# First layer's norm: factor by a ones product and ln/exp on ScalarE, gates of groups 0 and 1 by turns, x of group 1 earlier

## The chip, the cores and the metric

The kernel runs on all 8 cores of one Trainium2 chip. Each core computes 2,048 of the 16,384 output rows (and carries a halo of 128 rows on either side, so 2,304 rows in all). The metric is the time of the slowest core in device microseconds, the median of several runs. A core's engines are TensorE (PE), VectorE (DVE), ScalarE (ACT), GpSimd (POOL) and SyncE (SP), which here only issues DMAs.

## The reference, cut to what matters

```
def rms_norm(x, g):
    y = x * rsqrt(mean(x*x, axis=-1) + 1e-6)
    return y * g
# layer 0
h = rms_norm(x, norm_0)                                   # D = 1024 channels
a_u, a_v, a_gate, b_x, b_gate = split(h @ w_in_0)         # 5 x 1024 columns
yb = multiscale_pool_mixer(b_x, ...) * silu(b_gate)
ya = spatial_gating_mixer(a_u, a_v, ...) * silu(a_gate)
x = x + concat(ya, yb) @ w_out_0
# layer 1: rms_norm, windowed attention, silu gate, output product, residual; then a last rms_norm
```

The change touches only the first `rms_norm` and the product `silu(h @ b_gate)` that follows it.

## The kernel before, in words

Each engine has its own instruction list, written out by hand in program order; `Sched` adds a semaphore wait wherever an instruction reads or overwrites what another engine, or an earlier instruction, has written. Nothing is reordered: what stands later on an engine waits for what stands before it. `_waits` has one special rule: an instruction that reads a PSUM bank (its key begins with `pb`) also waits for every earlier reader of that bank, on its own engine too.

The first stage, up to about 112 us, works on x transposed (channels on partitions). The rows of a core are cut into five groups `j`: group 0 has 272 columns (256 of them for the gate), groups 1 to 4 have 512 each. x of a group arrives in four DMAs of two channel blocks (`xs1_0` to `xs1_3` for group 1), `kc` counts the eight channel blocks. For each group:

1. `n_sq` squares the eight blocks on ACT (`SQ`, `SA`, `SB`) and adds them up on DVE or POOL into `SA`.
2. `n_col` multiplies `SA` with a column of ones on PE (one column per 128 rows), DVE scales it (`R`), POOL raises it to the power -0.5, DVE writes a diagonal matrix `DG`.
3. `n_bc` multiplies ones with `DG` on PE, which gives the norm factor in a PSUM bank, the same on all partitions.
4. `n_h` makes `HT[j]`, eight DVE instructions, each x times the weight `G0C` times that PSUM bank.
5. `gate(j, c)` multiplies the weight `WBG[c]` with `HT[j]` on PE (eight matmuls), and ACT writes the SiLU of it to `YB`.

The main loop runs the gates in the order group 0 with c = 0 to 7, group 1, group 2 and so on; `plan` hangs the norm's steps of the next group behind gates of the current one. In group 4 the gates are interleaved with `fold`, which multiplies two weights into `WP`. The weights `WBG` are loaded by POOL's DMA queue (0 to 3 after the second piece of x of group 0 has landed, 4 to 7 after the second piece of group 1), x by SP's queue (group 1 after `WBG` 1 has landed). After this stage come the remaining products of layer 0, then layer 1; the change doesn't touch them.

Of the kernel before, what the change touches and what calls it, by code (L numbers as in the profile page):

```python
# [192 lines left out]
def build():  # L193
# [161 lines left out]
    def n_sq(j, kc):  # L355
        _, n, _ = GRP[j]
        x = xs(j)[:, kc, :]
        xk = xkey(j, kc // 2)
# [4 lines left out]
        if j >= 2 and kc == 4:
# [2 lines left out]
        sq, sqk = SQ[kc % 4], f'sq{kc % 4}'
# [1 line left out]
        if j >= 2 and kc > 4:
# [8 lines left out]

    def n_col(j):
        _, n, _ = GRP[j]
        sa, sak = SA[j % 2], f'sa{j % 2}'  # L380
        r4, r4k = R4[j % 2], f'r4_{j % 2}'
        pc, pck = next_pb()
        for b, m in blocks(n):
            S.mm(pc[0:m, b:b + 1], sa[:, 128 * b:128 * b + m], ONES[:, 0:1], True, True, [sak, 'ones'], [pck],
                 signal=(128 * b + m == n))
        full = n // 128
        S.ts('dve', r4[:, 0:full], pc[:, 0:full], 1.0 / D, EPS, ALU.mult, ALU.add, [pck], [r4k])
        if n % 128:
            m = n % 128
            S.ts('dve', r4[0:m, full:full + 1], pc[0:m, full:full + 1], 1.0 / D, EPS, ALU.mult, ALU.add, [pck], [r4k])  # L390
        nb = len(blocks(n))
        S.tt('pool', r4[:, 0:nb], r4[:, 0:nb], MHALF[:, 0:nb], ALU.pow, [r4k, 'mhalf'], [r4k])

        full = n // 128
        S.tt('dve', DG[:, 0:full * 128].rearrange("p (b q) -> p b q", b=full),
             IDF[:].unsqueeze(1).broadcast_to([128, full, 128]),
             r4[:, 0:full].unsqueeze(2).broadcast_to([128, full, 128]), ALU.mult, ['idf', r4k], ['dg'])
        if n % 128:
            m = n % 128
            S.ts('dve', DG[:, full * 128:n], IDF[:, 0:m], r4[:, full:full + 1], None, ALU.mult, None,  # L400
                 ['idf', r4k], ['dg'])
# [70 lines left out]
    S.wait_all('pool', ['xs1_1'])
    for c in range(4, 8):
        load_wbg(c)
    load_x(2, 'wbg5')
# [1 line left out]
    load_x(3, 'xs2_1')
    for j in range(5):
        for c in range(8):
            evac = gate(j, c)  # L480
            for fn in plan.get((j, c), ()):
                fn()
            evac()
            if (j, c) == (0, 7):
                load_x(4, 'xs0_1')
                S.dma('sp', BSC[:], d_bsc[:, :], writes=['bsc'], sem='c_bsc')
                S.dma('sp', EDGE[:], d_edge[:, :, :], writes=['edge'], sem='c_edge')
                S.dma('sp', BBC[:], d_bbc[:, :, :], writes=['bbc'], sem='c_bbc')
                S.dma('sp', GV[:], d_gv[:, :], writes=['gv'], sem='c_gv')
                S.dma('sp', ESK[:], d_sink[:, :], writes=['esk'], sem='c_esk')  # L490
            if (j, c) == (2, 3):
                S.wait_all('pool', ['xs1_1'])
                S.dma('pool', WG[:], d_wg[:, :, :, :], writes=['wg'], sem='c_wg')
                for h in range(4):
                    S.dma('pool', WXT[:, 2 * h:2 * h + 2, :], d_wxt[h], writes=[f'wxt{h}'], sem=f'wxt{h}')
                S.dma('pool', WST[:], d_wsT[:, :, :], writes=['wst'], sem='c_wst')
# [650 lines left out]
```

How the kernel before makes its waits and increments, by code:

```python
            def body(eng, prog=prog):  # L137
                for waits, fn, me in prog:
                    for sk, v in waits:
                        eng.wait_ge(self.sems[sk], v)
                    if fn is not None:
                        inst = fn(eng)
                        if me is not None:
                            inst.then_inc(self.sems[me[0]], 16 if me[0][0] == 'D' else 1)
```

## Time and profile before

| | us |
|---|---|
| median of 3 runs | 766.67 (765.82 to 767.08) |
| profiled execution | 766.46 |
| its span, slowest core (core 1) | 764.8 |
| spans of the eight cores | 762.0 to 764.8 |
| PE busy | 730.2 (95% of the span) |
| DVE, ACT, POOL busy | 447.6, 373.4, 183.0 |

A profile shows one execution. A timeline row gives the start of an instruction (or of several alike), its length, its engine, line and operands, how many there are, and in brackets how long the engine had been idle and what ended that. The 1.7 us between the span and the execution's time lie outside the instructions.

### The profile page before, as it was taken

The page shows a single profiled execution, that of the slowest core. Times are in us where ns is not written, and L with a number is a line of the kernel's source. Part 1 is how long each engine was busy: PE and PEld are TensorE (multiplying, and loading weights), DVE is VectorE, ACT ScalarE, POOL GpSimd, SP SyncE. Part 2 cuts the span into 40 slices and gives each one's busy share as a digit, 9 for nine tenths or more (in the row PEclk, how much of TensorE's full clock was granted, in tenths as well). Part 3 has the DMA queues.
Part 4 walks back from the last instruction along what each step waited for, and adds up shares of the span by engine and source line. Part 5 has one row for each costly group of instructions (what it writes and reads, how often), then busy time and mean ns, then how long its engine had stood idle before and what let it go on. Part 6 is the DMA issues. An engine that isn't in the chain of part 4 may idle for free.

```text
span 764.8 us, 13670 instructions; the slowest of 8 cores (762.0 to 764.8 us)
## 1 busy us (share of the span) xinstructions
PE 730.2 (95%) x4280; PEld 350.1 (46%) x4280; DVE 447.6 (59%) x713; ACT 373.4 (49%) x652; POOL 183.0 (24%) x286
## 2 busy tenths in 40 slices
PE   1889999999999999999999999999999999999994
PEld 0534554444445555555444444444444444444442
DVE  3556526999953455455331213357777777777765
ACT  2356244666777333233221112166766677666773
POOL 2134010200312444433222021122221212112121
PEclk9899999999999999999999999999999999999998
DMA  8954556000000465512788471353335334443332
GB/s 202 239 187 59 88 93 101 0 1 1 1 0 1 60 105 86 84 28 83 204 275 139 72 111 31 49 90 70 90 78 98 73 101 90 80 95 73 101 73 83
DMA packets 73477, 66.86 MB, mean 87 GB/s; under 512 B 59440, under 2 KB 59952, under 8 KB 73408
## 3 DMA queue, kind: packets, MB, share of 16 engines
q1 hardware_dynamic: 66144, 43.02, 22.2%
q0 software_dynamic: 7264, 22.98, 19.0%
q8 instruction: 36, 0.59, 0.3%
q14 instruction: 33, 0.27, 0.1%
HBM read 66.47 MB, written 8.39 MB: 98 GB/s over the span
## 4 chain that ended last, share of the span: by engine, by line
PE 90%; DVE 6%; issue 2%; DMA 1%; ACT 1%; POOL 0%; DVEq 0%; SPq 0%; POOLq 0%; ACTq 0%
PE ps L151 90%; DVE HT L177 4%; DMA X<-xb 1%; DVE SA L166 1%; ACT PTG L157 0%; DVEq L140 0%; DVE ORAW L166 0%; ACT JUNK L157 0%; POOL ST L173 0%; DVE OB L166 0%; ACT SQ L157 0%; DVE PTG L166 0%; POOL R L166 0%; ACT ORAW L161 0%; SPq L97 0%
## 5 line engine op out<-in xcount | busy, mean ns | idle before, releaser
L151 PE MATMUL ps<-HT,WUG 128*128 128x512 bf16 (+1 forms) x640 | 130.6, 358 | 0.0
L157 ACT ACTIVATE PTG<-ps 128x1024 bf16<-128x1024 f32 x96 | 96.6, 1023 | 2.1 <-PE ps L151 2.0
L151 PEld LDWEIGHTS ps<-HT,WUG 128*128 128x128 bf16 x640 | 61.0, 98 | 54.4
L151 PE MATMUL ps<-HT,WBG 128*128 128x512 bf16 (+1 forms) x320 | 73.6, 383 | 6.1 <-DVE HT L177 6.0
L166 DVE TENSOR_TENSOR X<-ps,X 128x512 f32<-128x512 f32 x38 | 26.2, 691 | 87.8 <-PE ps L151 70.8
L157 ACT ACTIVATE JUNK<-X 128x1024 bf16<-128x1024 f32 (+1 forms) x20 | 20.3, 1014 | 104.8 <-DVE X L166 104.6
L151 PE MATMUL ps<-WO0A,YA 128*128 128x512 bf16 x288 | 67.5, 379 | 0.0
L151 PE MATMUL ps<-WO0B,YB 128*128 128x512 bf16 x288 | 67.5, 379 | 0.0
L166 POOL TENSOR_TENSOR M<-M,UC 128x512 f32<-128x512 f32 (+1 forms) x40 | 46.3, 1156 | 82.2 <-DVE M L177 67.9
L173 POOL TENSOR_SCALAR ST<-ST 128x1 f32<-128x1 f32 x53 | 16.1, 304 | 201.4 <-ACT JUNK L157 199.9
L151 PE MATMUL ps<-HT,WP 128*128 128x512 bf16 (+1 forms) x320 | 64.0, 359 | 0.0
L151 PE MATMUL ps<-WV,HT 128*128 128x512 bf16 x288 | 63.3, 379 | 0.0
L177 DVE SCALAR_TENSOR_TENSOR YA<-M,TG 128x512 bf16<-128x512 f32 (+1 forms) x40 | 25.6, 639 | 62.8 <-POOL M L166 62.8
L151 PE MATMUL ps<-W1q,HT 128*128 128x512 bf16 x256 | 60.6, 380 | 0.0
L151 PE MATMUL ps<-W1g,HT 128*128 128x512 bf16 x256 | 60.4, 379 | 0.0
L151 PE MATMUL ps<-W1o,YT 128*128 128x512 bf16 x240 | 56.7, 379 | 0.7 <-DMA YT<-YB 0.6
L151 PEld LDWEIGHTS ps<-HT,WBG 128*128 128x128 bf16 x320 | 33.6, 106 | 44.1 <-issue 17.1
L157 ACT ACTIVATE UC<-ps 128x512 f32<-128x512 f32 (+1 forms) x40 | 22.2, 554 | 61.2 <-POOL M L166 44.3
L166 DVE TENSOR_TENSOR PTG<-PTG,MK 128x1024 bf16<-128x1024 bf16 x64 | 48.3, 754 | 5.4 <-ACT PTG L157 5.1
L161 ACT ACTIVATE ORAW<-ps 128x260 f32<-128x260 f32 x64 | 25.0, 391 | 49.0 <-PE ps L151 48.7
L151 PEld LDWEIGHTS ps<-HT,WP 128*128 128x128 bf16 x320 | 31.3, 98 | 31.4 <-issue 0.3
L151 PEld LDWEIGHTS ps<-WO0B,YB 128*128 128x128 bf16 x288 | 28.2, 98 | 34.0
(113 smaller groups left out, 1068.9 us busy)
## 6 DMA issues: line engine op xcount, KB each, us to landing
X<-xp SPq DMA_DIRECT2D x18, 512.0 KB, 9.0
XS<-xa SPq DMA_DIRECT2D x16, 512.0 KB, 6.3
out<-OB SPq DMA_DIRECT2D x15, 512.0 KB, 2.7
WUG<-wug POOLq DMA_DIRECT2D x8, 512.0 KB, 7.2
WBG<-wbg POOLq DMA_DIRECT2D x8, 256.0 KB, 6.9
WXT<-wxt POOLq DMA_DIRECT2D x4, 512.0 KB, 15.1
WV<-wv POOLq DMA_DIRECT2D x4, 512.0 KB, 6.3
WO0A<-wo POOLq DMA_DIRECT2D x4, 512.0 KB, 11.5
```

What stands on the lines that cost most here:

```text
L151: self.op('pe', lambda e: e.matmul(out, lhsT, rhs, start=start, stop=stop), reads, writes, signal)
L157: self.op('act', lambda e: e.activation(out=out, in_=in_, func=func, **kw), reads, writes)
L161: self.op('act', lambda e: e.activation(out=out, in_=in_, func=AF.Copy), reads, writes)
L166: self.op(eng, lambda e: e.tensor_tensor(out=out, in0=in0, in1=in1, op=op), reads, writes)
L173: self.op(eng, lambda e: e.tensor_scalar(out=out, in0=in0, scalar1=s1, scalar2=s2, op0=op0, op1=op1), reads, writes)
L177: self.op('dve', lambda e: e.scalar_tensor_tensor(out=out, in0=in0, scalar=scalar, in1=in1, op0=op0, op1=op1), reads, writes)
```

## The change

- `n_col` now multiplies a whole 128x128 matrix of ones with `SA`: the sum of squares comes out on every partition at once. `n_rs` (new) computes the factor on ACT as exp(-0.5 ln(sum/1024 + eps)) into an SBUF tile `RS`; POOL's power, `R`, `DG` and `n_bc` are gone, and `n_h` reads `RS`. For j > 0 a small Ln on `ONES` stands ahead of it.
- Group 1's squares stand ahead of group 0's first gate on ACT (five `SQ` tiles), and their adds are written out (`add1`), two chains `SA` and `SB`.
- The gates' order: (0,0) to (0,3), (1,0), (0,4), (1,1) to (1,4), then (0,5), (1,5), (0,6), (1,6), (0,7), (1,7), then groups 2 to 4 as before.
- The loads: `WBG` 0 after `x0_1`, x of group 1 after `x0_3`, `WBG` 1 to 4 after `xs1_1`, x of group 2 after `WBG` 2, `WBG` 5 to 7 after `xs2_0`, x of group 3 after `WBG` 6, x of group 4 after `xs0_1` (the tile `XS0` then holds group 3). The identity is not loaded at this point any more.

```diff
@@ load order
-    for c in range(4):
-        load_wbg(c)
-    load_x(1, 'wbg1')
+    load_wbg(0)
+    load_x(1, 'x0_3')
@@ the norm
     def n_col(j):
-        ... (a column of ones per 128 rows, R on DVE, power on POOL, DG on DVE)
-    def n_bc(j):
-        S.mm(pr[:, 0:n], ONES[:], DG[:, 0:n], True, True, ['ones', 'dg'], [prk])
+        pr, prk = next_pb()
+        S.mm(pr[:, 0:n], ONES[:], SA[j % 2][:, 0:n], True, True, ['ones', f'sa{j % 2}'], [prk])
+        nrm_pr[j] = (pr, prk)
+    def n_rs(j):
+        if j:
+            S.act(JUNK[:, 0:4], ONES[:, 0:4], AF.Ln, ['ones'], ['junk'])
+        S.act(rs[:, 0:n], pr[:, 0:n], AF.Ln, [prk, 'epsc'], [rsk], scale=1.0 / D, bias=EPSC[:, 0:1])
+        S.act(rs[:, 0:n], rs[:, 0:n], AF.Exp, [rsk], [rsk], scale=-0.5)
     def n_h(j, kc):
-        S.stt(HT[j][:, kc, :], xs(j)[:, kc, :], G0C[:, kc:kc + 1], pr[:, 0:n], ALU.mult, ALU.mult,
-              [xkey(j, kc // 2), 'g0', prk], [f'ht{j}_{kc}'])
+        S.stt(HT[j][:, kc, :], xs(j)[:, kc, :], G0C[:, kc:kc + 1], RS[j % 2][:, 0:n], ALU.mult, ALU.mult,
+              [xkey(j, kc // 2), 'g0', f'rs{j % 2}'], [f'ht{j}_{kc}'])
@@ the plan: what hangs behind which gate
-    put(0, 3, lambda: n_col(1))
-    put(0, 5, lambda: n_bc(1), *hs(1, *range(8)))
+    put(0, 1, lambda: n_col(1))
+    put(0, 2, lambda: n_rs(1), *hs(1, *range(8)), lambda: load_x(2, 'wbg2'))
+    put(1, 0, lambda: w_rest(range(5, 8), 'xs2_0'), *sqs(2, 0, 1, 2, 3))
+    put(0, 4, *sqs(2, 4, 5), lambda: load_x(3, 'wbg6'))
+    put(1, 3, lambda: n_col(2), lambda: load_x(4, 'xs0_1'), small_loads)
+    put(1, 4, lambda: n_rs(2), *hs(2, *range(8)))
-        put(j - 1, 4, lambda j=j: n_bc(j), *hs(j, *range(8)))
+        put(j - 1, 3, lambda j=j: n_rs(j), *hs(j, *range(8)))
@@ ahead of the gates
     n_col(0)
-    n_bc(0)
+    n_rs(0)
+    w_rest(range(1, 5), 'xs1_1')
+    for fn in sqs(1, 0, 1, 2, 3, 4, 5, 6):
+        fn()
     for kc in range(8):
         n_h(0, kc)
+    add1(SA[1], 'sa1', SQ[0], 'sq0')
+    n_sq(1, 7)
...
+    order = [(0, c) for c in range(4)] + [(1, 0), (0, 4)] + [(1, c) for c in range(1, 5)]
+    order += [(j, c) for c in range(5, 8) for j in range(2)] + [(j, c) for j in range(2, 5) for c in range(8)]
```

On PE, from the start to the first gate of group 1. Before, `HT_56` is group 0's h, `HT_57` group 1's, `WBG_88` is the weight 0 (`WBG_89` the weight 1, and so on), `SA_71` holds group 1's sum of squares:

```order
L151 MATMUL ps<-HT_56,WBG_91 128x256 x8
L151 MATMUL ps<-ONES,SA_71 128x1 x4
L151 MATMUL ps<-HT_56,WBG_92 128x256 x8
L151 MATMUL ps<-HT_56,WBG_93 128x256 x8
L151 MATMUL ps<-DG,ONES 128x512
L151 MATMUL ps<-HT_56,WBG_94 128x256 x8
L151 MATMUL ps<-HT_56,WBG_95 128x256 x8
L151 MATMUL ps<-HT_57,WBG_88 128x512 x8
```

Now the same place, where `HT_55` and `HT_56` are group 0's and group 1's h, and `WBG_89` is the weight 0:

```order
L151 MATMUL ps<-HT_55,WBG_89 128x256 x8
L151 MATMUL ps<-HT_55,WBG_90 128x256 x8
L151 MATMUL ps<-SA_71,ONES 128x512
L151 MATMUL ps<-HT_55,WBG_91 128x256 x8
L151 MATMUL ps<-HT_55,WBG_92 128x256 x8
L151 MATMUL ps<-HT_56,WBG_89 128x512 x8
L151 MATMUL ps<-HT_55,WBG_93 128x256 x8
L151 MATMUL ps<-HT_56,WBG_90 128x512 x8
```

Group 1's sum stands behind two gates of group 0 instead of four; its first gate behind four instead of eight; the other four gates of group 0 stand behind it.

On DVE, what makes group 1's h out of x, with the waits of each instruction. Before:

```order
L166 TENSOR_TENSOR SA_71<-SA_71,SQ_69 128x512 [waits E_dve,E_act]
L173 TENSOR_SCALAR R_1_48<-ps 128x4 [waits E_pe]
L166 TENSOR_TENSOR DG<-IDF,R_1_48 128x512 [waits E_pool]
L177 SCALAR_TENSOR_TENSOR HT_57<-XS_62,G0C,ps 128x512 [waits D_xs1_0,E_pe]
L177 SCALAR_TENSOR_TENSOR HT_57<-XS_62,G0C,ps 128x512 [waits E_dve]
L177 SCALAR_TENSOR_TENSOR HT_57<-XS_62,G0C,ps 128x512 [waits D_xs1_1,E_dve]
```

Now:

```order
L166 TENSOR_TENSOR SA_71<-SA_71,SB 128x512 [waits E_dve]
L166 TENSOR_TENSOR SA_71<-SA_71,SQ_65 128x512 [waits E_dve,E_act]
L177 SCALAR_TENSOR_TENSOR HT_56<-XS_61,G0C,RS_74 128x512 [waits D_xs1_0,E_act]
L177 SCALAR_TENSOR_TENSOR HT_56<-XS_61,G0C,RS_74 128x512
L177 SCALAR_TENSOR_TENSOR HT_56<-XS_61,G0C,RS_74 128x512 [waits D_xs1_1]
```

The scaling and the diagonal between sum and h are gone from DVE, and the wait of each `HT` instruction for the `HT` instruction before it (`E_dve`) is gone with the PSUM operand.

## Rows read from the trace of the kernel before

**Rows 1.** The page: the chain that ended last, by line.
```profile
PE ps L151 90%; DVE HT L177 4%; DMA X<-xb 1%; DVE SA L166 1%; ACT PTG L157 0%; DVEq L140 0%; DVE ORAW L166 0%; ACT JUNK L157 0%; POOL ST L173 0%; DVE OB L166 0%; ACT SQ L157 0%; DVE PTG L166 0%; POOL R L166 0%; ACT ORAW L161 0%; SPq L97 0%
```

**Rows 2.** Stretches (us): length, busy time (count) of each engine, clock, DMA.
```profile
0.00:112.00 112.00, 89.56 (x439) 47.46 (x439) 54.32 (x91) 46.79 (x90) 27.86 (x40) 0.95 0.65 147
112.00:764.80 652.80, 640.64 (x3842) 302.68 (x3841) 393.27 (x622) 326.63 (x563) 155.16 (x247) 1.00 0.38 77
```

**Rows 3.** Timeline, core 1, group 0's norm and h: start, length, instruction.
```profile
11.14 0.44 DVE L166 TENSOR_TENSOR SA<-SA,SQ 128x272 f32<-128x272 f32 x1 [0.17 <-DVE SA L166]
...
15.48 1.25 PE L151 MATMUL ps<-DG,ONES 128*128 128x272 f32 x2 [2.63 <-DVE DG L170]
16.83 4.10 DVE L177 SCALAR_TENSOR_TENSOR HT<-X,G0C,ps 128x272 bf16<-128x272 f32 x7 [1.50 <-PE ps L151]
```

**Rows 4.** Timeline, core 0: its last add of group 0.
```profile
9.60 0.44 DVE L166 TENSOR_TENSOR SA<-SA,SQ 128x272 f32<-128x272 f32 x1 [0.17 <-DVE SA L166]
```

**Rows 5.** Timeline, core 1: group 1's sum, factor and h.
```profile
27.88 0.69 DVE L166 TENSOR_TENSOR SA<-SA,SQ 128x512 f32<-128x512 f32 x1 [0.17 <-DVE SA L166]
...
33.42 1.92 PE L151 MATMUL ps<-DG,ONES 128*128 128x512 f32 x2
35.13 2.75 PE L151 MATMUL ps<-HT,WBG 128*128 128x256 bf16 x18
35.45 6.70 DVE L177 SCALAR_TENSOR_TENSOR HT<-XS,G0C,ps 128x512 bf16<-128x512 f32 x8 [2.99 <-PE ps L151]
42.30 5.52 PE L151 MATMUL ps<-HT,WBG 128*128 128x512 bf16 x17 [0.47 <-DVE HT L177]
```

**Rows 6.** Timeline, core 1, PE and DVE between groups 1 and 4.
```profile
47.65 0.95 PE L151 MATMUL ps<-ONES,SA 128*128 128x1 f32 x8
48.46 3.61 PE L151 MATMUL ps<-HT,WBG 128*128 128x512 bf16 x16
...
51.91 1.02 PE L151 MATMUL ps<-DG,ONES 128*128 128x512 f32 x2
52.77 6.85 PE L151 MATMUL ps<-HT,WBG 128*128 128x512 bf16 x31
...
75.78 3.83 PE L151 MATMUL ps<-HT,WBG 128*128 128x512 bf16 x17 [0.26 <-DVE HT L177]
91.68 0.38 PE L151 MATMUL ps<-HT,WBG 128*128 128x512 bf16 x1 [0.26 <-DVE HT L177]
```

**Rows 7.** Timeline: five scaled products in a row without a wait between them (pooling).
```profile
134.06 3.14 DVE L177 SCALAR_TENSOR_TENSOR YB<-TA,BSC,YB 128x256 bf16<-128x256 f32 x5
```

**Rows 8.** Line 157 on ACT: count, min/median/max ns, first and last start.
```profile
L157 ACT ACTIVATE SQ<-XS x25: 613/622/630, 18.0 to 75.1; 128x512 f32<-128x512 f32 x25
L157 ACT ACTIVATE JUNK<-VB x18: 1056/1057/1058, 131.6 to 237.1; 128x1024 bf16<-128x1024 bf16 x18
L157 ACT ACTIVATE VB<-VB,ST x18: 1131/1134/1148, 135.9 to 239.3; 128x1024 bf16<-128x1024 bf16 x18
```

**Rows 9.** Timeline: the switch of ACT's function table from SiLU to GELU.
```profile
128.92 1.28 ACT L157 ACT_TABLE_LOAD   x1 [1.11 <-PE ps L151]
130.21 1.29 ACT L157 ACTIVATE VB<-ps 128x512 bf16<-128x512 f32 x2
```

**Rows 10.** Two-microsecond stretches of PE: busy (count), granted clock, DMA share, GB/s.
```profile
44.00:46.00 2.00, 2.00 (x6) 0.50 0.91 313
46.00:48.00 2.00, 2.00 (x12) 0.95 1.03 418
```

**Rows 11.** Timeline, core 0: x of group 1 and weights 4 to 7.
```profile
14.09 31.37 SPq L97 DMA_DIRECT2D XS<-xa  x16
...
22.33 2.20 POOL L97 DMA_DIRECT2D WBG<-wbg  x4 [9.40 <-DMA XS<-xa]
25.50 1.15 ACT L157 ACTIVATE SQ<-XS 128x512 f32<-128x512 f32 x2 [0.78 <-DMA XS<-xa]
```

**Rows 12.** Core 0: time to landing of all `WBG` loads up to 40 us.
```profile
DMA to landing us min/median/max: 5.6/7.6/9.3
```

More of the change, by code:

```diff
@@ L243, in build @@
     ST = C.at("ST", [128, 64], F32)
-    R4 = [C.at(f"R4_{i}", [128, 4], F32) for i in range(2)]
+    EPSC = C.at("EPSC", [128, 4], F32)
     JUNK = C.at("JUNK", [128, D], BF16)
@@ L289, in build @@
     XS.append(rya.at("XS2", [128, 8, 512], F32))
-    SQ = [rya.at(f"SQ{i}", [128, 512], F32) for i in range(4)]
+    SQ = [rya.at(f"SQ{i}", [128, 512], F32) for i in range(5)]
     SA = [rya.at(f"SA{i}", [128, 512], F32) for i in range(2)]
     SB = rya.at("SB", [128, 512], F32)
-    DG = rya.at("DG", [128, 512], F32)
+    RS = [rya.at(f"RS{i}", [128, 512], F32) for i in range(2)]
     rya = region('YA')
@@ L362, in n_sq @@
             return
[L363 removed]
+        if j and kc == 4:
             S.act(SB[:, 0:n], x, AF.Square, [xk], ['sb'])
             return
[L366 removed]
+        i = kc % 5 if j == 0 else {1: 0, 2: 1, 3: 2, 5: 3, 6: 4, 7: 0}[kc]
+        sq, sqk = SQ[i], f'sq{i}'
         S.act(sq[:, 0:n], x, AF.Square, [xk], [sqk])
[L368 removed]
+        if j == 1:
+            return
+        if j and kc > 4:
             S.tt('dve', SB[:, 0:n], SB[:, 0:n], sq[:, 0:n], ALU.add, ['sb', sqk], ['sb'])
@@ L372, in n_sq @@
             return
-        S.tt('dve' if j < 2 else 'pool', sa[:, 0:n], sa[:, 0:n], sq[:, 0:n], ALU.add, [sak, sqk], [sak])
-    def blocks(n):
-        return [(b, min(128, n - 128 * b)) for b in range((n + 127) // 128)]
+        S.tt('dve' if j == 0 else 'pool', sa[:, 0:n], sa[:, 0:n], sq[:, 0:n], ALU.add, [sak, sqk], [sak])
     def n_col(j):
         _, n, _ = GRP[j]
[L380 to L401, printed above, removed]
@@ L442, in sqs, with w_rest, small_loads, load_fold @@
         return [lambda kc=kc: n_sq(j, kc) for kc in kcs]
+    def w_rest(cs, after):
+        S.wait_all('pool', [after])
+        for c in cs:
+            load_wbg(c)
+    def small_loads():
+        S.dma('sp', BSC[:], d_bsc[:, :], writes=['bsc'], sem='c_bsc')
+        S.dma('sp', EDGE[:], d_edge[:, :, :], writes=['edge'], sem='c_edge')
+        S.dma('sp', BBC[:], d_bbc[:, :, :], writes=['bbc'], sem='c_bbc')
+        S.dma('sp', GV[:], d_gv[:, :], writes=['gv'], sem='c_gv')
+        S.dma('sp', ESK[:], d_sink[:, :], writes=['esk'], sem='c_esk')
+    def load_fold():
+        S.wait_all('pool', ['xs1_1'])
+        S.dma('pool', WG[:], d_wg[:, :, :, :], writes=['wg'], sem='c_wg')
+        for h in range(4):
+            S.dma('pool', WXT[:, 2 * h:2 * h + 2, :], d_wxt[h], writes=[f'wxt{h}'], sem=f'wxt{h}')
+        S.dma('pool', WST[:], d_wsT[:, :, :], writes=['wst'], sem='c_wst')
+    def add1(a, ak, b, bk):
+        S.tt('dve', a[:], a[:], b[:], ALU.add, [ak, bk], [ak])
     plan = {}
@@ L468, in build @@
     n_col(0)
-    n_bc(0)
+    n_rs(0)
+    w_rest(range(1, 5), 'xs1_1')
+    for fn in sqs(1, 0, 1, 2, 3, 4, 5, 6):
+        fn()
     for kc in range(8):
         n_h(0, kc)
[L472 to L475, printed above, removed]
-    S.alias([f'xs0_{h}' for h in range(4)], [f'x0_{h}' for h in range(4)])
[L477 to L496, printed above, removed]
+    add1(SA[1], 'sa1', SQ[0], 'sq0')
+    n_sq(1, 7)
+    add1(SA[1], 'sa1', SQ[1], 'sq1')
+    add1(SB, 'sb', SQ[3], 'sq3')
+    add1(SA[1], 'sa1', SQ[2], 'sq2')
+    add1(SB, 'sb', SQ[4], 'sq4')
+    add1(SA[1], 'sa1', SB, 'sb')
+    add1(SA[1], 'sa1', SQ[0], 'sq0')
+    S.alias([f'xs0_{h}' for h in range(4)], [f'x0_{h}' for h in range(4)])
+    order = [(0, c) for c in range(4)] + [(1, 0), (0, 4)] + [(1, c) for c in range(1, 5)]
+    order += [(j, c) for c in range(5, 8) for j in range(2)] + [(j, c) for j in range(2, 5) for c in range(8)]
+    for j, c in order:
+        evac = gate(j, c)
+        for fn in plan.get((j, c), ()):
+            fn()
+        evac()
     for g, w in enumerate(POOLW):
```

20 lines of the change are left out of this document (7 added, 13 removed).

## The prediction

> **What bounds the kernel now.** I read the chain of waits first: 90% of the span is PE, and what is not PE lies in x's first load, the adds `SA` and the instructions `HT` of the first layer [rows 1]. The stretches say where: behind 112 us PE is busy 640.6 of 652.8 us, before it 89.6 of 112 [rows 2]. So behind the first stage PE is the bound, each microsecond by which that stage ends sooner comes off the time whole, and the sum is about the instant at which PE reaches the last matmul of gate (4,0), at 91.68 us [rows 6]; the folds that follow run without a gap. That instant follows from two pieces: when the last `HT` of group 1 is there (PE is held by each of them; the last one releases the matmul at 42.30 [rows 5]), and how much PE does from there to 91.68.
>
> In the first piece the chain is: `SA` of group 0 done at 11.58 (11.14 + 0.44), column sum, scale, power, diagonal, broadcast, first `HT` at 16.83 [rows 3]; group 1's adds done at 28.57, the same detour, `HT` from 35.45 [rows 5]. In the second piece PE has no idle time but that for `HT`. Two groups lie a constant 15.90 us apart (75.78 to 91.68) [rows 6].
>
> **Durations used.** A full-speed 512-column matmul: 16 of them between 48.46 and 51.91, 0.216 each, so 0.108 for 256 columns. Column sums: 47.65 to 48.46, 0.81. The ones product of 512 fp32 columns: 51.91 to 52.77, 0.86 [rows 6]; at the slow clock 33.42 to 35.13, 1.71, and 1.92 to its end [rows 5]; 272 columns 1.25 [rows 3]. The new `n_col` is of the same form as that product, so I take the same. Ln and Exp are not in the trace at this size; a 512-column ACT instruction is 0.62 (squares), and a pointer operand adds 0.08 (1134 against 1057 ns) [rows 8], so Ln 0.70 and Exp 0.62, for 272 columns 0.50 and 0.42. Wait of an engine for its own last result: 0.17 [rows 3].
>
> **Group 0.** `SA` ends at 11.58 on core 1, but at 10.04 on core 0 [rows 4], though the same weights lie behind x there. Now only weight 0 shares the queues, so I take 9.9 (bounds 9.1 and 11.6). From `SA` to `HT`: 0.14 to start PE, 1.25, then 0.05, Ln 0.50, 0.17, Exp 0.42, 0.10 = 2.65, against 5.25 before (16.83 - 11.58). First `HT` at 12.55. The eight `HT` were 0.60 apart ((4.10 - 0.50) / 6 [rows 3]), because each reads the bank that the one before it read and so waits for it. `RS` lies in SBUF and has no such wait. The nearest row is the five scaled products of the pooling: by the same code they carry a pointer, have no wait, and take 3.14 in all though their own lengths (one of 0.48, four of 0.74) make 3.46 [rows 7]; they overlap by 0.08. So 0.41 apart: 7 x 0.41 + 0.50 = 3.4, end at 15.95. If it is not the wait that spaces them, 0.60 stays; that is a rival.
>
> **Group 1's sum.** Its squares now stand ahead of the SiLUs on ACT and its seven adds right behind `HT` of group 0. An add takes 0.69, spaced 0.86 where it needs the one before it and 0.79 where the two chains alternate: 0.86 x 3 + 0.79 x 3 + 0.69 = 5.65, done at 21.6 (before 28.57). That holds if the pieces of x are there: the last has to land by about 19. Then PE at 21.75, 1.92 at the slow clock (PE has just been idle), 0.05, 0.70, 0.17, 0.62, 0.07: first `HT` at 25.3, eight of them 7 x 0.66 + 0.75 = 5.4 instead of 6.70, last at 30.7. The table load ahead of Ln (1.28, below) lies beside PE's wait. Gates (0,2) and (0,3) (3.4 at the slow clock) lie beside the factor and the first `HT`. So the matmul that stood at 42.30 stands at 30.8.
>
> **What PE does from there.** Before, 49.38 us (91.68 - 42.30): 192 matmuls of 512 columns 41.4, three column sums 2.4, three broadcasts 2.6, waits for `HT` 1.3 (0.43 at each of three groups), and 1.7 for the clock: the 17 matmuls from 42.30 last until 47.65, 5.35 instead of 3.67. There the granted clock was 0.50 (1.2 GHz) between 44 and 46 and 0.95 in the next two microseconds [rows 10], after a stretch in which PE had idled between `HT`s. Now: 41.4, gates (0,4) to (0,7) 32 x 0.108 = 3.5, three ones products 2.6, and 1.7 for the clock again, since PE again idles between `HT`s (bounds 0 and 3.4, twice what it was). Sum 49.2. Waits for `HT` go: counted from a group's start, its third gate ends at 5.2 and the sum product at 6.0; on ACT the SiLU 5.9, table load 7.2, small Ln 7.4, Ln 8.1, Exp 8.9; `HT` ends at 9.0 + 5.4 = 14.4, and the next group starts at 13.8 + 0.86 = 14.7. So the last matmul of (4,0) is at 30.8 + 49.2 = 80.0: 11.7 sooner.
>
> **ACT's tables.** Ln and Exp need another table than SiLU, so there are nine more loads of 1.28 (one after group 0's factor, two for each further one). The one switch that the trace shows in full costs just that: load at 128.92, next instruction at 130.21 [rows 9]. In a group ACT then has eight SiLUs and eight squares at about 0.52 spacing, 8.3, two loads and the small Ln 2.8, Ln and Exp 1.3: 12.4 of 14.7, hidden, with PSUM's banks as slack. The Trainium skill, "ScalarE: Activation LUTs", section "What ACT_TABLE_LOAD costs", adds a drain to each load, 2.66 us for a switch; by that, ACT would have about 15.2 in each group, `HT` would end about 1.4 later, and the gain would shrink by an estimated 1 to 2 us. This trace doesn't show that drain. That Ln followed by Exp needs one load and not two is stated on the same page, section "Table sets: the hidden batching unit"; no row here shows it.
>
> **The loads.** They are the one thing that I take off. Weight 1 is issued only when the second piece of x of group 1 is there, and the sum product of group 1 stands behind gate (0,1). On core 0, x of group 1 was issued at 14.09, its second piece let POOL go at 22.33 (8.2 later), its last one ACT at 25.50 (11.4 later) [rows 11]; weights took 5.6 to 9.3 to land, 7.6 in the middle [rows 12]. Now issued at about 8.3, with fewer weights beside it: second piece by 16.5 at the latest, last by 19.7. Weight 1 then lands at 24.1 at worst; gate (0,1) takes 1.7 at the slow clock, so the sum product starts at 25.8 instead of 21.75: 4.0 late. If x is 2 us quicker and the weight takes 5.6, nothing is late. The slowest core counts, so I take 2.5 of 0 to 4.0. Weights 2 to 7 and the later groups have more room: x of group 2 is wanted by about 35 and is in by about 31 to 35, x of group 3 by about 50. `WXT` for the folds is issued some 15 us sooner, as the folds are 12 sooner.
>
> **Sum.** 11.7 - 2.5 = 9.2 sooner. The profiled execution took 766.46, near the median of 766.67, so 757.3 on the profile's own footing, 757.4 beside the median.
>
> **Rivals.**
> 1. The chain of loads decides more than I think: weight 1 waits for x of group 1, x of group 2 for weight 2, weights 5 to 7 for x of group 2, x of group 3 for weight 6. For: DMA was at 0.91 and 1.03 of its time even at 44 to 48 us [rows 10]. Against: the same bytes had to arrive before. If gates of group 1 or `HT` of group 2 wait another 3 to 6 us, 760 to 764. Chance 0.17.
> 2. The spacing of `HT` is not the wait: 1.7 + 1.3 = 3.0 less gained, `HT` of the later groups ends at 15.7, still in time for its last matmul. 760.4. The other engines give no sign of it. Chance 0.06.
> 3. ACT becomes the bound by its switches (the page's drain, or Ln and Exp in two tables, 1.28 more each): 1 to 3 us less, 758.5 to 760.5. Chance 0.06.
> 4. Slower. The same chain of loads, with each link as long as core 0's longest [rows 11, 12]: x of group 0 at 9, then 11.4 and 9.3 in turn (x, weight 2, x, weight 6, x) puts x of group 3 at about 62; its sum is 3 later, its last `HT` another 9 later, at 74, and the last matmul of (4,0) one group later, at about 89, still 3 sooner than now. The point from which it decides is 3 us more than that over the five links together; with 4.5 to 8 more it is 768 to 772. For: each link waits for a landing of the one before, which the kernel before does less. Against: all five would have to be worse than what was seen once. Chance 0.06.
>
> The forecast has 0.65; its own range is 754.5 to 760. Below it, `SA` of group 0 at 9.1, no clock loss and a quick weight 1 give 14 off, 752.5. The range is 753 to 763. A difference of 0.2% (1.5 us) is about what this kernel's measurement can tell from none. Faster by more: 0.89; within: 0.04; slower: 0.07.
>
> **What would show it.** `HT` in the changed profile 0.66 apart, first `HT` of group 0 at about 12.5 and of group 1 between 25 and 29; last matmul of (4,0) between 80 and 83; groups 14.7 apart; twelve table loads of 1.28 with no PE wait behind them; the stretch behind the folds unchanged within a microsecond. Wrong if PE waits for `WBG` by more than 4 us, if POOL or SP holds x of group 2 beyond 35, if the groups stay over 15.5 apart, or if PE loses more than 4 us at 1.2 GHz behind group 1.

## The result and the profile after

The changed kernel takes 764.75 us (median of 8 executions, 762.68 to 766.20) against 766.64 of the kernel before: a ratio of 0.9977, interval 0.9968 to 0.9986. In a second comparison (5 executions) it took 763.35, ratio 0.9963 (0.9950 to 0.9976). So it is faster by 2 to 3 us, and not by the 9.3 that were predicted; 757.3 lies outside both. Over these 13 executions the mean over the eight cores fell from 763.1 (13 executions of the kernel before) to 759.8, the slowest core only from 764.9 to 762.8: part of the gain is lost between the cores. One execution each of five kernels further down (840.39 us of the one with the factor in PSUM, for example) ran with one die's cores at a lower granted clock; it is in the medians and left out of ratios and of means over cores.

The profiled execution took 762.68, span 761.1 (core 4). Its stretches, to be set beside [rows 2]:

```profile
0.00:112.00 112.00, 88.81 (x427) 44.34 (x428) 53.66 (x80) 66.62 (x118) 25.66 (x36) 0.97 0.70 151
112.00:761.10 649.10, 636.62 (x3817) 300.40 (x3814) 392.65 (x620) 324.29 (x557) 159.13 (x244) 0.99 0.37 77
```

Two marks split each core's span: the start of the first fold on PE (the first product that makes `WP`), and what follows. Before, the first fold was at 89.3 to 91.9 us (mean 90.8) and 672.6 to 672.9 followed on all cores. After, it is at 83.3 to 86.6 (mean 84.9), 5.9 sooner, and 672.9 to 675.1 follow (mean 674.0), 1.3 more. Core 1, before's slowest, got its first fold 8.6 sooner (83.29), close to the 9.2 of the prediction; core 4, the slowest now, only 4.7 (91.22 to 86.49).

Timeline of core 4 from group 0's sum to group 4's h (PE, ACT, DVE and POOL; `...` marks rows left out), to be set beside [rows 3, 5, 6]:

```profile
10.38 1.24 PE L151 MATMUL ps<-SA,ONES 128*128 128x272 f32 x2 [10.38 <-DVE SA L166]
11.72 0.49 ACT L157 ACTIVATE RS<-ps,EPSC 128x272 f32<-128x272 f32 x1 [2.52 <-PE ps L151]
12.30 0.43 ACT L157 ACTIVATE RS<-RS 128x272 f32<-128x272 f32 x1
12.83 3.39 DVE L177 SCALAR_TENSOR_TENSOR HT<-X,G0C,RS 128x272 bf16<-128x272 f32 x8 [2.60 <-ACT RS L157]
...
22.70 1.86 PE L151 MATMUL ps<-HT,WBG 128*128 128x256 bf16 x8 [5.96 <-DMA WBG<-wbg]
22.92 0.69 DVE L166 TENSOR_TENSOR SA<-SA,SQ 128x512 f32<-128x512 f32 x1 [0.58 <-ACT YB L157]
24.36 1.91 PE L151 MATMUL ps<-SA,ONES 128*128 128x512 f32 x2
...
27.96 6.87 DVE L177 SCALAR_TENSOR_TENSOR HT<-XS,G0C,RS 128x512 bf16<-128x512 f32 x8 [4.35 <-ACT RS L157]
...
32.97 1.30 POOL L166 TENSOR_TENSOR SA<-SA,SQ 128x512 f32<-128x512 f32 x1
...
59.54 1.02 PE L151 MATMUL ps<-SA,ONES 128*128 128x512 f32 x2
...
61.82 0.67 ACT L157 ACTIVATE RS<-ps,EPSC 128x512 f32<-128x512 f32 x1
...
63.32 7.42 DVE L177 SCALAR_TENSOR_TENSOR HT<-XS,G0C,RS 128x512 bf16<-128x512 f32 x8 [4.13 <-ACT RS L157]
...
66.80 1.72 POOL L166 TENSOR_TENSOR SA<-SA,SQ 128x512 f32<-128x512 f32 x1 [6.66 <-ACT SQ L157]
68.72 1.48 POOL L166 TENSOR_TENSOR SA<-SA,SQ 128x512 f32<-128x512 f32 x1 [0.20 <-ACT YB L157]
...
75.20 1.10 PE L151 MATMUL ps<-SA,ONES 128*128 128x512 f32 x2 [0.48 <-DVE SA L166]
...
78.33 5.39 DVE L177 SCALAR_TENSOR_TENSOR HT<-XS,G0C,RS 128x512 bf16<-128x512 f32 x8 [3.38 <-ACT RS L157]
```

Group 0 is as forecast: sum done at 10.2, 2.60 to the first `HT`, `HT` 0.41 apart. But eight `HT` of 512 columns take 5.39 only in group 4; in groups 1 to 3 they take 6.87, 6.41 and 7.42, and each long one lies beside an add on POOL, most of which are themselves stretched from 1.27 to 1.48 or 1.75. The sum products of groups 3 and 4 are 15.66 apart (59.54 to 75.20), not 14.7. All 32 instructions `HT` of 512 columns of this core, and of core 5 of the kernel before with the wait of `HT` for `HT` removed (an experiment below; count, min/median/max ns):

```profile
L177 DVE SCALAR_TENSOR_TENSOR HT<-XS,G0C,RS x32: 743/746/2222, 28.0 to 83.0; 128x512 bf16<-128x512 f32 x32
```
```profile
L180 DVE SCALAR_TENSOR_TENSOR HT<-XS,G0C,ps x32: 742/743/748, 36.2 to 87.0; 128x512 bf16<-128x512 f32 x32
```

With the factor in PSUM none is long. The change gave `HT` a second SBUF operand, and POOL's add has two. Over the eight cores 226 of the 256 `HT` take 742 to 753 ns and 30 take 1747 to 2280, with none between. The Trainium skill, "SBUF — State Buffer", section "Who interferes with whom", has the rule: a VectorE instruction with two SBUF inputs contends with a GpSimd instruction that reads SBUF, and the ports that they share are locked by one of them at a time. The trace agrees, and the prediction missed it.

The trace of the kernel before shows both halves of it already, on core 1 (timeline, POOL and DVE). Eight `HT` with one SBUF operand run beside POOL's adds and none is over 0.75 us, but the add `SB`, which has two, takes 0.93 instead of 0.69 where it starts before POOL's add has ended:

```profile
41.18 1.27 POOL L166 TENSOR_TENSOR SA<-SA,SQ 128x512 f32<-128x512 f32 x1 [0.20 <-POOL SA L166]
42.07 0.93 DVE L166 TENSOR_TENSOR SB<-SB,SQ 128x512 f32<-128x512 f32 x1
```

In the last 30 us, PE on core 4 and on core 1 (timeline):

```profile
738.57 0.46 PE L151 MATMUL ps<-VV,PTG 128*128 128x65 bf16 x10 [0.83 <-DVE PTG L166]
738.96 0.39 PE L151 MATMUL ps<-QT,KT 64*128 64x512 bf16 x2
740.00 3.31 PE L151 MATMUL ps<-W1o,YT 128*128 128x512 bf16 x8 [0.65 <-DMA YT<-YB]
```
```profile
736.75 1.89 PE L151 MATMUL ps<-W1o,YT 128*128 128x512 bf16 x8 [0.64 <-DMA YT<-YB]
```

The same eight matmuls take 3.31 on one core and 1.89 on the other. Core 4's granted clock there (stretch, its length, PE busy, clock, DMA), at full speed before and behind it:

```profile
738.00:740.00 2.00, 0.79 (x13) 1.00 0.71 130
740.00:742.00 2.00, 2.00 (x6) 0.57 0.00 0
742.00:744.00 2.00, 2.00 (x25) 0.57 0.00 0
744.00:746.00 2.00, 1.95 (x17) 1.00 0.00 0
```

Five of eight cores have more than 674.4 behind the first fold; four of them (0, 4, 5, 7) lost 1.7 of it to such a fall, core 3 waited 1.6, until 511.5 us, for a transposing copy (`HT<-HB`). In the profile of the kernel before PE's wait at that `PTG` was 0.46 and no core fell. But the longer wait is not shown to be the cause: without the wait of `HT` for `HT`, the kernel before still has 0.46 there, and three of its cores fell all the same, core 0 behind a later wait (timeline of PE, and its clock):

```profile
749.50 0.54 PE L157 MATMUL ps<-IDENT,YB 128*128 128x128 bf16 x4 [0.70 <-DVE OB L169]
750.00:752.00 2.00, 2.00 (x7) 0.50 0.28 113
```

### The profile page after: what moved, and what is told of

It reads as the page before. It is cut to its first block, busy times and chain, and to the rows that moved or that the text cites. A ratio compares the mean times of both kernels' runs of the same rounds, so it can differ in the third digit from the quotient of the medians.

```text
span 761.1 us, 13517 instructions; the slowest of 8 cores (756.2 to 761.1 us)
## 1 busy us (share of the span) xinstructions
PE 725.4 (95%) x4242; PEld 344.7 (45%) x4242; DVE 446.3 (59%) x700; ACT 390.9 (51%) x675; POOL 184.8 (24%) x280
## 4 chain that ended last, share of the span: by engine, by line
PE 90%; DVE 3%; DMA 3%; issue 2%; ACT 1%; SPq 0%; POOL 0%; DVEq 0%; POOLq 0%; ACTq 0%
PE ps L151 90%; DVE HT L177 2%; DMA XS<-xa 1%; DMA X<-xb 1%; DMA WBG<-wbg 1%; DVE SB L166 0%; DMA YT<-YB 0%; ACT RS L157 0%; DVE ORAW L166 0%; SPq L97 0%; POOL ST L173 0%; ACT L157 0%; ACT JUNK L157 0%; ACT YB L157 0%; DVE YB L166 0%
## 5 line engine op out<-in xcount | busy, mean ns | idle before, releaser
L151 PE MATMUL ps<-HT,WBG 128*128 128x512 bf16 (+1 forms) x320 | 71.7, 376 | 12.3 <-DVE HT L177 6.1
L157 ACT ACTIVATE JUNK<-X 128x1024 bf16<-128x1024 f32 (+1 forms) x20 | 20.3, 1014 | 104.8 <-DVE X L166 104.7
L166 POOL TENSOR_TENSOR M<-M,UC 128x512 f32<-128x512 f32 (+1 forms) x40 | 46.3, 1158 | 82.3 <-DVE M L177 68.2
L151 PEld LDWEIGHTS ps<-WV,HT 128*128 128x128 bf16 x288 | 28.2, 98 | 33.9
```

What stands on the lines that cost most here:

```text
L151: self.op('pe', lambda e: e.matmul(out, lhsT, rhs, start=start, stop=stop), reads, writes, signal)
L157: self.op('act', lambda e: e.activation(out=out, in_=in_, func=func, **kw), reads, writes)
L166: self.op(eng, lambda e: e.tensor_tensor(out=out, in0=in0, in1=in1, op=op), reads, writes)
```

## Experiments

"Mean core" is the mean over cores and executions, "slowest" the mean of each execution's slowest core. "First fold" and "rest" (span less first fold) come from the eight cores of one profile each. The ratio is to executions of the kernel before taken together with those of the row; these gave a mean core of 763.1 for the first five rows and 762.7 for the last four.

| kernel | us | ratio to before (interval) | mean core | slowest | first fold, mean (range) | rest |
|---|---|---|---|---|---|---|
| before | 766.75 | | 763.1 | 764.9 | 90.8 (89.3-91.9) | 672.6-672.9 |
| changed, 13 executions | 764.75, 763.35 | 0.9977, 0.9963 | 759.8 | 762.8 | 84.9 (83.3-86.6) | 672.9-675.1 |
| factor in PSUM | 759.00 | 0.9905 (0.9889-0.9920) | 755.1 | 757.9 | 81.6 (79.7-84.3) | 672.9-676.1 |
| before, no wait of `HT` for `HT` | 764.38 | 0.9967 (0.9955-0.9979) | 760.2 | 762.6 | 87.2 (85.5-89.1) | 672.6-674.2 |
| weight 1 early | 764.52 | 0.9973 (0.9962-0.9984) | 759.6 | 763.1 | 85.8 (82.6-87.6) | 672.9-675.8 |
| adds on DVE | 758.73 | 0.9901 (0.9886-0.9917) | 755.0 | 757.0 | 81.5 (79.0-83.7) | 673.0-673.5 |
| norm alone | 780.10 | 1.0183 (1.0168-1.0197) | 776.0 | 778.6 | 102.2 (100.3-104.2) | 673.3-674.4 |
| sum ahead of gate (0,1) | 758.22 | 0.9904 (0.9889-0.9919) | 754.9 | 757.2 | 80.6 (78.7-82.4) | 672.9-676.1 |
| the same with fillers | 757.11 | 0.9882 (0.9867-0.9898) | 754.1 | 755.5 | 81.1 (78.1-82.3) | 672.9-673.0 |

**The changed kernel again.**

> The changed kernel as it is, for comparison on the same chip. Theory: the first stage's end (first fold) is 83 to 87 us, unlike from core to core by the granted clock behind group 1 and by when weight 1 lands, and 2 us more are lost in the last 20 us on about half of the cores, where the clock falls after PE's waits. Then the slowest core is 3 to 4 us above the mean core in every run, time 763 to 766, and the last 20 us show a stretch at about 0.5 to 0.6 of the clock on some cores and not on others. Rival: the difference between cores is fixed to the core; then the same cores (0, 3, 4) are slow again.

Slow now were cores 4 and 7 (first folds 88.70 and 87.18), no longer 0 and 3, so the rival falls. The slowest core was 1.5 to 4.4 above the mean core over the executions, not 3 to 4 in every one. Three of core 7's `HT` of group 1 met POOL adds (timeline, DVE):

```profile
26.28 9.05 DVE L177 SCALAR_TENSOR_TENSOR HT<-XS,G0C,RS 128x512 bf16<-128x512 f32 x8 [3.65 <-ACT RS L157]
```

Only core 7 lost 1.7 to the clock in the last 30 us here, against four cores in the first profile; core 0 waited 1.7 for a transposing copy.

**Factor in PSUM.**

```diff
-        S.act(rs[:, 0:n], pr[:, 0:n], AF.Ln, [prk, 'epsc'], [rsk], scale=1.0 / D, bias=EPSC[:, 0:1])
-        S.act(rs[:, 0:n], rs[:, 0:n], AF.Exp, [rsk], [rsk], scale=-0.5)
+        S.act(pr[:, 0:n], pr[:, 0:n], AF.Ln, [prk, 'epsc'], [prk], scale=1.0 / D, bias=EPSC[:, 0:1])
+        S.act(pr[:, 0:n], pr[:, 0:n], AF.Exp, [prk], [prk, rsk], scale=-0.5)
     (n_h reads pr, ordered by rsk, with no wait for the HT before it)
```

> The changed kernel, but the factor stays in its PSUM bank (Ln and Exp in place) and HT reads it there, without a wait on the HT before it. Theory A (with the factor in SBUF, HT has two SBUF operands and is held while POOL works): HT of 512 columns lie 0.66 apart and none lasts over 0.9 us (changed: up to 2.28), eight of group 3 take 5.4 instead of 7.42, the sum products of groups 3 and 4 lie 14.7 apart instead of 15.66, the first fold comes 1 to 2 us sooner, the time falls by 1 to 2. Theory B (they are stretched by DMA traffic or by something else that has nothing to do with the second operand): HT are stretched as before, no change. Theory C (PSUM operand alone spaces them 0.82 apart): 1 to 2 us slower.

Theory A, and more than expected. All `HT`, core 0, and its group 3:

```profile
L180 DVE SCALAR_TENSOR_TENSOR HT<-XS,G0C,ps x32: 739/740/747, 29.4 to 81.0; 128x512 bf16<-128x512 f32 x32
```
```profile
61.72 5.36 DVE L180 SCALAR_TENSOR_TENSOR HT<-XS,G0C,ps 128x512 bf16<-128x512 f32 x8 [4.09 <-ACT ps L160]
```

On every core eight take 5.35 to 5.36; POOL's adds beside them take 1.27 again, and the sum products of groups 3 and 4 are 14.73 to 14.75 apart. Mean core 4.7 less than changed, slowest 4.9 (4.3 and 4.4 against the five executions of the changed kernel that were taken together with it). Of the 3.3 us at the first fold, 0.9 is in groups 3 to 4; most of the rest lies between the sum products of groups 1 and 2 (18.3 in the profile of the changed kernel, 16.3 here), where PE no longer waits as long for `HT` and loses to the clock behind group 1 on average 0.9 instead of 2.6 (half the length of each core's stretch at 0.50; cores 6 and 7 of the changed kernel lost another 1.3 between groups 2 and 3, where 0.81 was granted for 7.5 us).

**Adds on DVE.** The other side of the same collision: the factor stays in SBUF, POOL's adds go.

```diff
-        S.tt('dve' if j == 0 else 'pool', sa[:, 0:n], sa[:, 0:n], sq[:, 0:n], ALU.add, [sak, sqk], [sak])
+        S.tt('dve', sa[:, 0:n], sa[:, 0:n], sq[:, 0:n], ALU.add, [sak, sqk], [sak])
```

> The changed kernel, factor in SBUF as there, but the three adds of groups 2 to 4 that stood on POOL stand on DVE (2.1 us more DVE work per group). Theory A (an HT with two SBUF operands is held as long as a POOL add runs): with no POOL add in the stage every HT of 512 columns takes 0.75 and eight take 5.4 in all groups on all cores, no SB add lasts over 0.9, sum products of groups 3 and 4 14.7 apart, first fold 81 to 84, time within 1.5 us of the 759.0 with the factor in PSUM. Theory B (POOL issuing DMAs, or DMA traffic, holds HT): the stretched HT of group 1 stay, no gain there. Theory C (DVE becomes the bound): HT even, but the groups over 15.5 apart.

Theory A. Core 7:

```profile
L177 DVE SCALAR_TENSOR_TENSOR HT<-XS,G0C,RS x32: 741/743/754, 29.0 to 80.6; 128x512 bf16<-128x512 f32 x32
```

No `HT` is long though POOL issues the same DMAs, so it is POOL's adds and not its DMA work. 758.73 against 759.00, first fold 81.5 against 81.6: two edits that share little but the collision give the same. The sum products of groups 3 and 4 are 14.88 apart, 0.15 more than with the factor in PSUM.

**Before, without the wait of `HT` for `HT`.**

```diff
-              [xkey(j, kc // 2), 'g0', prk], [f'ht{j}_{kc}'])
+              [xkey(j, kc // 2), 'g0', f'nrm{j % 2}'], [f'ht{j}_{kc}'])
     (the broadcast product writes nrm as well; the bank's next writer still waits for the HT)
```

> The kernel before, with one thing changed: HT no longer waits for the HT before it, though it still reads the factor from PSUM. If the wait made the spacing: HT 0.66 apart, eight of group 1 5.4 instead of 6.70, the three waits of PE of 0.43 for HT at groups 2 to 4 gone, the first fold 2.6 us sooner (about 88.5 instead of 91), time 764.0. If not: no change.

Confirmed: eight `HT` take 5.36 instead of 6.70 on all cores, 764.38 for 764.0 expected. The first fold comes 3.5 sooner instead of 2.6, and 0.6 of that is lost again behind it. One dependence that was not needed gave as much as the whole change.

**Weight 1 early.**

```diff
     load_wbg(0)
+    load_wbg(1)
     load_x(1, 'x0_3')
...
-    w_rest(range(1, 5), 'xs1_1')
+    w_rest(range(2, 5), 'xs1_1')
```

> The changed kernel, but weight 1 is issued right behind weight 0 instead of behind the second piece of x of group 1. Theory A (its late landing holds gate (0,1) and with it the sum product of group 1 on cores 0, 3, 4): PE's wait for WBG at gate (0,1), 3.9 to 6.8 us, goes on all cores, sum product of group 1 at 22.4 on all, first fold 1 to 2.5 sooner on those cores, nothing on cores 2, 5, 6; time 1 to 2 less. Theory B (the queues were full anyway): x of group 1 lands later by as much as weight 1 takes, squares later by 1.5 or more, no gain. Theory C (clock decides): first fold sooner, but the slowest core's time moves by less than 0.5 as it is set by the clock.

Theory B. PE's wait for `WBG` (3.95 to 6.8 us on the changed kernel's cores) is gone on all, and the sum product of group 1 is at 23.7 to 25.0 (mean 24.3) where it was at 22.4 to 25.2 (mean 23.7): the last piece of x of group 1 lands at 20.2 on the mean instead of 19.2, and the sum, which now ends last on all cores, waits for it. More `HT` meet POOL's adds too, 38 of 256 instead of 30.

**Norm alone.** The order of gates and loads as before, `n_col`, `n_rs` and `n_h` of the changed kernel in the places of the old `n_col`, `n_bc` and `n_h`.

> The kernel before with the new norm alone (ones product with the sum, Ln and Exp on ACT into SBUF); order of gates, squares and loads as before. From group 1's sum to its first HT 3.5 instead of 6.9 us where ACT gets to it, HT 0.66 apart: last HT of group 1 at about 38.5 instead of 42.2, PE's waits of 0.43 gone. First fold 86 to 87 instead of 91, time 761.5 to 762.5, if POOL's adds hold HT only where they don't count. If they count as in the changed kernel: 1 to 2 later. If the gain of the change came from the order and the loads, this one gives less than 2 us.

Wrong by 18 us. The slow step, PE, ACT, DVE and POOL on core 6:

```profile
51.40 1.02 PE L151 MATMUL ps<-SA,ONES 128*128 128x512 f32 x2
...
56.27 0.67 ACT L157 ACTIVATE RS<-ps,EPSC 128x512 f32<-128x512 f32 x1
...
57.76 8.43 DVE L177 SCALAR_TENSOR_TENSOR HT<-XS,G0C,RS 128x512 bf16<-128x512 f32 x8 [8.55 <-ACT RS L157]
...
64.67 0.38 PE L151 MATMUL ps<-HT,WBG 128*128 128x512 bf16 x1 [1.30 <-DVE HT L177]
...
66.34 5.52 PE L151 MATMUL ps<-HT,WBG 128*128 128x512 bf16 x17 [1.30 <-DVE HT L177]
...
71.69 1.02 PE L151 MATMUL ps<-SA,ONES 128*128 128x512 f32 x2
```

In `n_bc`'s place Ln stands behind one more SiLU and starts 4.9 behind the sum product (2.3 in the changed kernel), POOL's adds hold `HT` to 8.43, and the last `HT` comes after PE has reached the group: sum products 20.3 apart instead of 15.9. Part of the loss is the clock: half the length of the stretches at 0.50 ahead of 100 us is 11.3 us on the mean core, against 4.5 in the kernel before. So in the old plan's places the new norm costs 14 us, and how the factor's path is placed among the gates matters as much as its length. Ln one gate sooner with everything else as before was not run, so how much of it that alone would mend is open; nor was what the gates' order and the loads do without the new norm.

**Sum ahead of gate (0,1)**, on the factor in PSUM.

```diff
-    put(0, 1, lambda: n_col(1))
-    put(0, 2, lambda: n_rs(1), *hs(1, *range(8)), lambda: load_x(2, 'wbg2'))
+    put(0, 0, lambda: n_col(1), lambda: n_rs(1), *hs(1, *range(8)))
+    put(0, 2, lambda: load_x(2, 'wbg2'))
```

> The factor stays in PSUM (as in the second run, 759.0), and group 1's sum product, its Ln and Exp and its HT stand behind gate (0,0) instead of (0,1) and (0,2): PE no longer waits for weight 1 before it, and ACT's SiLU of (0,0) with its table load stands behind them. Theory A (the late weight decides on the slow cores): sum product at 21.5 to 22.5 on all cores (there 21.5 to 26.1), first fold 79 to 81.5 on all, slowest core 2 to 3 us less, time 756 to 757. Theory B (x of group 1 is as late as weight 1 on these cores, and the sum waits for it): gain under 1 us. Theory C: weight 1 and the gates of group 0 then stand late and hold (1,0): gain under 1 us, PE waits for WBG until 28.

Nearer to B: the sum product is at 21.8 to 25.1 (mean 23.1, there 23.7), the first fold 1.0 sooner, the mean core 0.3 less. The kernel before, taken beside each, was 0.4 lower here too, so the 0.3 can't be told from nothing. PE now waits for the sum itself on all cores, so what spreads them there is x of group 1. In this profile five of eight cores have 674.4 or more behind the first fold.

**Fillers.** Before the real work in PE's waits, `S.mm(p, FIL, FIL, True, True, ...)` on zeros into a bank that nobody reads (`W1o` in place of `FIL` at the end): 56 in the first stage, and 8 in the last 30 us (3 ahead of the first `VV,PTG` of the last tile, 2 ahead of `W1o,YT`, 3 ahead of `W1o,HT`).

> As the run before this (sum product ahead of gate (0,1)), plus matmuls of zeros that nobody reads where PE waits: 18 ahead of the first sum product, 6 behind it, one before each matmul of gates (0,0) and (1,0), 16 around group 1's sum product, and 8 in the waits of the last 20 us. Theory A (the clock fell because PE idled, and costs 1.7 us for each such stretch): granted clock 1.00 from about 10 us to the end on all cores, sum products of 512 columns 0.9 instead of 1.9, first fold 1.5 to 3 sooner than without (78 to 79.5), the stretch behind it 672.9 on all cores and never 674.5, cores within 2 us of each other, time 753 to 755. Theory B: the clock falls all the same; no gain. Theory C: the fillers push the sum products or gates back: first fold later than without.

In the last 30 us theory A: 672.9 to 673.0 on all eight cores, and at 757.11 this is the fastest version that computes everything, its slowest core 1.4 above the mean instead of 2.3; 753 to 755 was expected. The fillers alone in the changed kernel were not run. In the first stage theory A fails, and the first fold comes 0.5 later than without fillers: the clock rose early (at 5 to 8 us instead of 25 to 30), but on seven cores it fell when PE ran out of fillers at 18.3 us and waited for group 1's sum, core 2:

```profile
18.00:20.00 2.00, 0.29 (x2) 1.00 0.11 40
20.00:22.00 2.00, 0.00 (x0) 0.96 0.99 127
22.00:24.00 2.00, 0.21 (x1) 0.50 0.98 139
24.00:26.00 2.00, 2.00 (x3) 0.50 1.15 157
```

**Four kernels on a base of their own.** The next four leave something out that the changed lines don't touch: layer 1's 67 transposing copies are plain copies of the same bytes, without the transposition. Their times are compared with the first of them alone.

> The kernel with group 1's sum ahead of gate (0,1), with one thing replaced that the changed lines don't touch: the 67 transposing copies of layer 1 on SP's queue are plain copies of the same bytes, so the transposition is left out. It is the base for the other three of this call and its time is compared with theirs alone. The first stage is as before (first fold 78.7 to 82.4 us); the stretch behind it may differ from 672.9 by some microseconds. The 60th record of DVE (last add of group 1's sum) starts 0.57 behind the add before it, and YB<-ORAW,SG in the last 30 us 0.54, as in all runs so far.

757.49; mean core 753.6, slowest 755.8, first fold 80.8, rest 672.5 to 672.6 but for one core (674.0).

```diff
+    for i in range(28):
+        S.op('dve', lambda e, i=i: e.memset(PAD[:, i:i + 1], 0.0), writes=[f'pad{i}'])
```

> As the first of this call (plain copies in place of transposing ones), plus 28 tiny memsets on DVE in the first 4 us, while it waits for x. Theory A (at every 256 records of DVE's program, the 60th, the 1596th and those between, an instruction starts 0.4 late): the last add of group 1's sum starts 0.17 behind the one before it, YB<-ORAW,SG in the last 30 us 0.17 instead of 0.54 and PE's wait for PTG there 0.46 instead of 0.83; the 28 memsets move these places to where DVE waits anyway; mean core 0.5 to 0.8 less than in the first of this call. Theory B (those instructions wait for their data or for two semaphores at once): 0.57 and 0.54 stay, no change.

Group 1's last two adds on core 0, in the base and with the memsets (DVE):

```profile
21.82 0.69 DVE L170 TENSOR_TENSOR SA<-SA,SB 128x512 f32<-128x512 f32 x1
23.09 0.69 DVE L170 TENSOR_TENSOR SA<-SA,SQ 128x512 f32<-128x512 f32 x1 [0.57 <-DVE SA L170]
```
```profile
19.89 0.69 DVE L170 TENSOR_TENSOR SA<-SA,SB 128x512 f32<-128x512 f32 x1
20.76 0.69 DVE L170 TENSOR_TENSOR SA<-SA,SQ 128x512 f32<-128x512 f32 x1 [0.17 <-DVE SA L170]
```

And in the last 30 us with the memsets:

```profile
727.92 0.69 DVE L170 TENSOR_TENSOR YB<-ORAW,SG 128x512 bf16<-128x512 f32 x1 [0.17 <-DVE ORAW L170]
...
730.56 0.46 PE L155 MATMUL ps<-VV,PTG 128*128 128x65 bf16 x10 [0.46 <-DVE PTG L170]
```

Theory A: both places are on time again. The time (756.99) moved by 0.5, the mean core by 0.3 (0.5 to 0.8 expected), which these runs can't tell from nothing.

> As the first of this call, plus matmuls of zeros that nobody reads: 22 ahead of the first sum product, 8 behind it, one before each matmul of gates (0,0) and (1,0), 26 behind gate (0,0) so that PE works until 21 us, 4 behind group 1's sum product, 8 in the waits of the last 30 us. In the run with fewer (12 behind gate (0,0), until 18.3 us) the clock fell to 1.2 GHz from 21 to 29 us on seven of eight cores. Theory A (it falls because PE idles): no fall at 21 to 29 us, first fold 78 to 79.5 on all cores, the stretch behind the folds the same on all cores within 0.3, mean core 1.5 to 2.5 less than in the first of this call. Theory B (something else makes it fall): falls as before, mean core 0 to 1 less.

Neither theory whole: 757.43, mean core 753.4, first fold 80.9 (78.4 to 82.5). The clock fell on four cores instead of seven, 1.7 us lost on each (two of them at 24 us, one at 11.7, one at 40.0), and the first fold did not move on the mean. What took the gain is the next load: on six of eight cores PE then waits 0.8 to 2.3 us for group 2's sum, core 5 for example at 39.20, as x of group 2 lets ACT start only at 30.08 there (timeline, ACT and PE):

```profile
30.08 0.63 ACT L161 ACTIVATE SA<-XS 128x512 f32<-128x512 f32 x1 [1.87 <-DMA XS<-xa]
39.20 1.10 PE L155 MATMUL ps<-SA,ONES 128*128 128x512 f32 x2 [1.76 <-DVE SA L170]
```

Cores 0 and 7, which have no such wait, reach the first fold at 78.5 and 78.4.

> Fillers and the 28 memsets together on the first of this call. If both theories A hold and the parts add up: mean core 2 to 3.3 less than in the first of this call, cores within 2 us of each other, first fold 77.5 to 79. If the clock's loss and the late DVE instruction cover each other, the sum is less than the parts.

758.04, mean core 753.5, slowest 756.5. The parts do not add up: the first fold is at 81.1 on the mean (79.2 to 84.0), no sooner than in the base.

## Why the prediction was wrong, step by step

- **Group 0, `SA` at 9.9, 2.65 to `HT`, 0.41 apart.** Right: sum product at 9.9 to 10.7 (10.04 by the forecast), 2.60, 3.39 for eight.
- **No wait between `HT`, so 0.66 apart.** Right as far as it goes (5.39 for eight where nothing meets them, and taking that wait out of the kernel before gives 2.4 us). The second rival is out.
- **"eight of them 7 x 0.66 + 0.75 = 5.4 instead of 6.70".** This is the step that failed: the length of `HT` with both operands in SBUF, beside POOL's adds. The row that it was read from, [rows 7], has two SBUF operands, but it was not asked what runs on POOL beside it: there only an instruction of 128x1, in the first stage POOL's adds of 128x512. Measured: 5.39 to 7.68 in group 1 (up to 9.05 in the second profile), 6.41 in group 2, 7.42 in group 3. It cost the mean core 4.7 us and the slowest 4.9 by the factor in PSUM, 4.8 and 5.8 by the adds on DVE. No rival named it, though POOL's three adds per group and the second SBUF operand both stand in the code; 757.3 with the measured 4.7 is 762.0.
- **Sum of group 1 at 21.75, loads take 2.5 off.** Right: 22.4 to 25.2, mean 23.7, against 24.25. On five of eight cores weight 1 and gate (0,1) ended last, as the bound had it; on cores 2, 5 and 6 the sum itself did, by 0.2 to 0.3, and there the late DVE instruction counts.
- **49.2 of PE's work behind group 1, 1.7 of it for the clock.** The count was right (14.73 for groups 3 to 4 with the factor in PSUM, 14.7 forecast), the clock took 2.6 on the mean, inside the bounds; with no `HT` held it took 0.9.
- **Sum: 9.2.** With the factor in PSUM the first fold comes 9.2 sooner on the mean (90.8 to 81.6), and the time is 759.0, inside the range. That the mean hits 9.2 exactly is partly luck, as the clock took 0.9 there and not the 1.7 of the sum. The 1.7 from 757.3 to 759.0 has the size of what the next point says.
- **"the stretch behind the folds unchanged within a microsecond".** Wrong by up to 2.5 on single cores and 1.3 on the mean. PE's wait at `PTG` grew by 0.37; beside that the clock fell in the last 30 us on some cores, or PE waited for a transposing copy near 510 us. What brings either on one core and not on another is open. The metric is the slowest core: in the five profiles of versions with the new plan and POOL's adds (changed twice, factor in PSUM, weight 1 early, sum ahead of gate (0,1)) two to five cores lost 1.4 or more there, and in four the slowest was one of them.
- **Table loads hidden.** Right: twelve of 1.28, none with a wait of PE behind it. One load serves Ln and Exp, and no drain shows: in the first stage the loads start 0.02 behind the instruction before them (0.2 at most), and the next one starts 0.01 behind the load. The third and fourth rivals did not happen; in the first, weight 1 waited as priced, the later groups' loads did not.
- **The signs of being wrong.** Four of them came: PE waited for `WBG` by more than 4 us on seven of eight cores, the groups stayed 15.66 apart, SP's x of group 2 landed after 35 on four cores (35.1 to 36.0), and in the second profile core 7 lost 5.1 at 1.2 GHz. The second and the fourth go with the step that failed. The late weight was inside what the sum had taken off, and for group 2's sum PE had no wait over 0.6.

## What to carry to other kernels

When an operand moves from PSUM to SBUF, look at what the other engine of the pair runs at that time: here an instruction on VectorE with two SBUF inputs took 1.75 us or more instead of 0.75 wherever it met a GpSimd add that reads SBUF, and moving either one out gave it back (4.7 us of the mean core). Look also for dependences that the code adds by a rule and the data does not need; one of them was worth as much as the whole change. And a term read from a single row holds only with the neighbours of that row.
